# A diffusion layer with product-key experts on 8 cores: key rows gathered first, then value rows, a reciprocal moved behind fillers, and a final norm in halves

## The chip, the cores and the metric

The kernel runs on one Trainium2 chip, on all 8 of its cores, in one launch and in float32. Each core computes 64 of the 512 latent tokens and needs nothing from the others; cores share the chip's memory in pairs. The metric is the device time of the slowest core, in microseconds (us).

## The reference

One layer: adaLN modulation, neighbourhood attention and latent attention with gates, an output projection, then a product-key expert layer (PEER). The last part is the one that the change touches most:

```python
v1, i1 = lax.top_k(sc[:, :, 0], PEER_TOPK)
v2, i2 = lax.top_k(sc[:, :, 1], PEER_TOPK)
...
idx = jnp.take_along_axis(cand_i, pos, axis=-1)
gate = jax.nn.softmax(top_s, axis=-1).astype(h.dtype)
...
act = jax.nn.gelu(jnp.einsum('td,thkd->thk', hb, u[ib]), approximate=False)
return jnp.einsum('thk,thkd->td', gb * act, v[ib])
...
x = x + gt2 * _rms(_peer(h2, lp), lp['g_post_ffn'])
```

With 8 heads and 16 choices each, every token reads 128 rows of `peer_u` and 128 rows of `peer_v`, of 2048 floats. The reference's query norm of the latent attention is `_rms(cq, g_q) @ w_q_b`.

## The kernel before, in words

**Weights** come through a ring in SBUF (`w`). The list `UNITS` is the order in which SP loads them, mostly 1 MB at a time. Before each load SP waits until the units that held its place in the ring are used: by TensorE (semaphore `unit_done`, line 323) or by VectorE (`fill_used`, line 325). Two kinds of unit stand in the one list. TensorE's units (`ka`, `va`, `cq`, `gate`, `qb`, `wo`, `wq`, `gt2`, ...) are multiplied in their order. The 56 filler units (`ada2`, `gt2_dve`) belong to a matrix-vector product that VectorE does alone, 2048 columns at a time (`fill`, line 597), whenever its own program allows.

**The place of the reciprocal.** VectorE runs 12 + 3 + 12 + `FILL_CQ` = 47 filler units, then waits for the root of the query norm and takes its reciprocal (line 669), then goes on with filler units. The root (ScalarE, line 451) needs a small matmul (line 1018) that TensorE does behind `va` unit 4; TensorE then has four `gate` units (line 890) and `va` unit 5 (line 1028). In SP's list the order is: `va` 4, fillers 49 and 50, `gate` 0 to 3, fillers 51 and 52, `va` 5. The place of `gate` 2 in the ring is that of filler 48.

**The experts' rows.** POOL issues 64 gathers of `peer_u` and 64 of `peer_v` (line 348), each of 128 rows of 8 KB, one token's, into slots of SBUF: seven for keys (`u_slot`) and seven for values (`v_slot`), alternating, the values two tokens behind. The first four tokens' gathers come before POOL waits for TensorE's last `gt2` unit, whose ring space the other slots take. A key slot is free when both products of its token are done (`dot_ok`), a value slot when its token's rows are added (`pv_ok`).

**The token loop.** For each token TensorE spreads the token's activations over 128 partitions in two halves (`spread`: eight matmuls, lines 1304 and 1305), VectorE multiplies each half with the key rows and sums (line 847), and for each two tokens (`BATCH`) VectorE adds the halves (line 852), ScalarE takes the gelu (line 565) and VectorE writes two weights into the diagonal of `wz` (`weigh`, line 836). Three tokens behind, TensorE multiplies the value rows by `wz` and adds them up in two PSUM banks (`add_rows`, line 1314).

**The end.** ScalarE squares both banks and sums (line 567), TensorE adds the two halves of the partitions (line 1018), ScalarE takes the root (line 569, a table load in front of it), VectorE the reciprocal (line 870), the product with the gate (line 873) and the sum with `x1` (line 875), and SP stores the output (line 337). Each is one instruction over 1024 elements.

## Time and profile before

| | |
|---|---|
| median of 3 runs (lowest, highest) | 1200.85 us (1200.84, 1201.74) |
| the profiled execution | 1192.09 us |
| its span, the slowest core (3) | 1190.3 us |
| spans of the cores 0 to 7 | 1189.8, 1179.8, 1181.4, 1190.3, 1190.0, 1182.4, 1180.0, 1187.0 us |
| busy share TensorE, VectorE, ScalarE, POOL | 83%, 36%, 9%, 11% |
| moved by DMA | 376.45 MB, mean 316 GB/s |
| gathers (`software_dynamic` queue) | 134.25 MB |

The span runs from the core's first instruction to its last. The profile is of one execution, on its slowest core unless another is named. PE is TensorE's multiplying, PEld its loading of weights, DVE VectorE, ACT ScalarE, SPq the queue of SP; L847 is line 847 of the kernel. A share of DMA is the mean over 16 DMA engines and can read a little above 1. "Idle before <- X" is how long the engine had waited and what ended the wait. PEclk is TensorE's granted clock, 1.00 being 2.4 GHz and 0.50 being 1.2 GHz. Ends of matmuls are modelled.

### The profile page before, as it was taken

Reading aid. Unit: us, or ns where it says so; the run is one execution under the profiler, and the core shown is the slowest. Engines: PE = TensorE matmul, PEld = TensorE weight load, DVE = VectorE, ACT = ScalarE, POOL = GpSimd, SP = SyncE. Lnnn points to the kernel's source line nnn. Section 1 sums busy time; section 2 is a strip of 40 time slices with the busy share of each in tenths; the row PEclk is TensorE's granted clock in tenths of the full one; section 3 lists DMA queues with packets and bytes.
Section 4 is the critical chain, followed back from the end, with each engine's and each line's share of the span. In section 5 each row is a group of like instructions: output and inputs, shape, how many; then the busy total and the mean of one; then the engine's idle time right before and its main releaser. Section 6 shows DMA issues by size and latency. Waiting matters only on the chain.

```text
span 1190.3 us, 9895 instructions; the slowest of 8 cores (1179.8 to 1190.3 us)
## 1 busy us (share of the span) xinstructions
PE 993.3 (83%) x4025; PEld 432.1 (36%) x4025; DVE 428.0 (36%) x708; ACT 110.3 (9%) x236; POOL 128.2 (11%) x135
## 2 busy tenths in 40 slices
PE   0689899999999959999999977759777767777775
PEld 0333334554433313345466323124333323333332
DVE  4800175562233240231111102755434443344333
ACT  4211102000000100222111001100000000000001
POOL 2000000000000000000000000053233323232310
PEclk9878899888899979999999897868998998999998
DMA  9999998979869799799956999999999999999996
GB/s 277 343 340 332 294 342 297 310 289 323 325 253 341 282 297 324 271 331 346 334 203 232 328 347 346 343 305 342 344 329 338 343 334 336 344 332 338 342 334 242
DMA packets 55949, 376.45 MB, mean 316 GB/s; under 512 B 6736, under 2 KB 7648, under 8 KB 15072
## 3 DMA queue, kind: packets, MB, share of 16 engines
q1 hardware_dynamic: 35856, 239.89, 58.7%
q0 software_dynamic: 18464, 134.25, 33.0%
q10 hardware_dynamic: 1584, 1.68, 0.5%
q8 instruction: 32, 0.52, 0.2%
q14 instruction: 13, 0.11, 0.0%
HBM read 375.27 MB, written 0.52 MB: 316 GB/s over the span
## 4 chain that ended last, share of the span: by engine, by line
PE 52%; DMA 41%; DVE 3%; SPq 1%; ACT 1%; issue 1%; another core or an unknown queue 1%; POOL 0%; ACTq 0%; DVEq 0%
DMA u<-peer_u,idx 24%; PE ps L890 10%; PE ps L986 9%; PE ps L932 9%; PE ps L1028 7%; DMA w<-mod 5%; DMA v<-peer_v,idx 3%; DMA w<-va 3%; DMA w<-wq 2%; DMA w<-wo 2%; PE ps L1162 2%; DMA w<-gt 2%; PE ps L1192 2%; DVE u L847 2%; PE ps L1314 2%; PE ps L903 1%
## 5 line engine op out<-in xcount | busy, mean ns | idle before, releaser
L847 DVE SCALAR_TENSOR_TENSOR u<-u,ps 128x1024 f32<-128x1024 f32 x128 | 151.5, 1219 | 222.0 <-DMA u<-peer_u,idx 203.6
L1304 PE MATMUL ps<-h_hi,ident_r 128*128 128x512 f32 x256 | 124.1, 485 | 94.7 <-DVE u L847 93.7
L597 DVE SCALAR_TENSOR_TENSOR acc<-w,c,acc 128x2048 f32<-128x2048 f32 x56 | 131.5, 2349 | 130.7 <-DMA w<-ada 114.6
L348 POOL DMA_INDIRECT u<-peer_u,idx x64 | 60.0, 937 | 862.0 <-DVE idx L815 770.6
L1314 PE MATMUL ps<-v,wz 128*64 128x512 f32 x512 | 135.2, 653 | 3.9 <-DMA v<-peer_v,idx 3.4
L1304 PEld LDWEIGHTS ps<-h_hi,ident_r 128*128 128x128 f32 x256 | 53.0, 207 | 178.0 <-DVE u L847 167.5
L1305 PE MATMUL ps<-h_lo,ident_r 128*128 128x512 f32 x256 | 113.3, 443 | 0.0
L986 PE MATMUL ps<-x_kv,w 128*128 128x448 f32 x256 | 112.5, 606 | 0.0
L1028 PE MATMUL ps<-w,x_kv 128*128 128x512 f32 x192 | 93.0, 622 | 8.0 <-DMA w<-va 8.0
L890 PE MATMUL ps<-w,h_own 128*64 128x512 f32 (+1 forms) x384 | 87.4, 598 | 5.9 <-DMA w<-gate 5.8
L348 POOL DMA_INDIRECT v<-peer_v,idx x64 | 59.9, 937 | 157.1 <-PE ps L1314 151.4
L986 PEld LDWEIGHTS ps<-x_kv,w 128*128 128x128 f32 x256 | 54.0, 213 | 58.1 <-issue 58.1
L932 PE MATMUL ps<-w,x_kv 128*128 128x512 f32 (+1 forms) x128 | 70.7, 690 | 0.0
L1314 PEld LDWEIGHTS ps<-v,wz 128*64 128x64 f32 x512 | 35.7, 151 | 76.8 <-issue 76.7
L1305 PEld LDWEIGHTS ps<-h_lo,ident_r 128*128 128x128 f32 x256 | 54.6, 213 | 7.6
L1028 PEld LDWEIGHTS ps<-w,x_kv 128*128 128x128 f32 x192 | 34.6, 194 | 53.8 <-issue 43.6
L932 PE MATMUL ps<-w,x_rest 128*128 128x512 f32 (+1 forms) x96 | 53.4, 680 | 0.0
L890 PEld LDWEIGHTS ps<-w,h_own 128*64 128x64 f32 x384 | 26.5, 140 | 58.1 <-issue 48.7
L903 PE MATMUL ps<-w,csilu 128*32 128x256 f32 (+2 forms) x512 | 37.1, 444 | 11.0 <-DMA w<-mod 9.5
L565 ACT ACTIVATE eact<-dsum 128x2 f32<-128x2 f32 x32 | 6.5, 204 | 393.1 <-DVE dsum L852 381.1
L932 PEld LDWEIGHTS ps<-w,x_kv 128*128 128x128 f32 (+1 forms) x128 | 24.2, 203 | 41.7 <-issue 40.1
L890 PE MATMUL ps<-w,h2T 128*64 128x512 f32 x128 | 31.9, 652 | 2.1 <-DMA w<-wq 2.0
(241 smaller groups left out, 710.9 us busy)
## 6 DMA issues: line engine op xcount, KB each, us to landing
w<-ada SPq DMA_DIRECT2D x48, 1024.0 KB, 12.3
w<-gate SPq DMA_DIRECT2D x32, 1024.0 KB, 15.6
w<-mod SPq DMA_DIRECT2D x20, 1024.0 KB, 21.6
w<-wo SPq DMA_DIRECT2D x16, 1024.0 KB, 16.9
w<-wq SPq DMA_DIRECT2D x16, 1024.0 KB, 27.9
w<-mod SPq DMA_DIRECT2D x16, 768.0 KB, 12.7
w<-ka SPq DMA_DIRECT2D x8, 1024.0 KB, 11.1
w<-qa SPq DMA_DIRECT2D x8, 1024.0 KB, 9.1
```

Source lines behind the costliest of these rows:

```text
L348: pool.indirect_dma_start(slots[t % len(slots)][:, :], None, a[src], bass.IndirectOffsetOnAxis(ap=M.idx[:, t:t + 1], axis=0)).then_inc(ld[ ...
L597: dve.scalar_tensor_tensor(M.acc[:, section, :], M.w[:, PLACE[at]:PLACE[at] + D], M.c1[:, k:k + 1], M.acc[:, section, :], ALU.mult, ALU.ad ...
L847: dve.scalar_tensor_tensor(rows, rows, 1.0, psf[:, 512 * b:512 * b + 1024], ALU.mult, ALU.mult, accum_out=M.dots[:, t, j:j + 1]).then_inc( ...
L890: t = pe.matmul(ps[half(h), bank, 0:width], xT[:, k0 + k, :], w[:, k, h, :], start=first and k == 0, stop=last and k == n - 1)
L903: t = pe.matmul(ps[32 * q:32 * q + 32, 7, 0:n], M.csilu[:, 2 * k:2 * k + 32], w[:, kk, n * q:n * q + n], start=(k == 0), stop=(k == KD - 1))
L932: t = pe.matmul(ps[rows_of, c, :], x, w[:, i, :], start=(k == 0), stop=(k == KD - 1))
L986: t = pe.matmul(ps[:, K_BANKS[b % 2], 0:NKV], w[:, k, :], M.x_kv[:, k, :], start=(k == 0), stop=(k == KD - 1))
L1028: pe.matmul(ps[:, 1 + c, :], M.x_kv[:, k, P * c:P * c + P], w[:, k - k0, :], start=(k == 0), stop=(k == KD - 1))
L1162: pe.matmul(out, M.q_abs[:, s, r, :], M.ckvT[:, r, t0:t1], start=(r == 0), stop=False)
L1304: pe.matmul(out, pick, M.h2_hi[:, j, :], start=True, stop=False)
L1305: last = pe.matmul(out, pick, M.h2_lo[:, j, :], start=False, stop=True)
L1314: last = pe.matmul(ps[half(h), j, :], M.wz[:, t, :], v_slot[t % V_SLOTS][:, at:at + 512], start=(t == 0), stop=(t == OWN - 1))
```

## The change

It does four things. `FILL_CQ` goes from 20 to 23, so that 50 filler units stand ahead of the query norm's reciprocal. All 64 key gathers are issued first, then all 64 value gathers, through one set of fourteen slots (`row_slot`); the first seven come before the wait for the last `gt2` unit, and a value gather waits for a key product or, from the fifteenth on, for the rows added from its slot. The sum, gelu and weight are made token by token, the weight between the two products of the next token, and TensorE adds value rows only after the last token's spreading. The final norm is shared: ScalarE squares one PSUM bank while VectorE multiplies the other with the gate, then they change places; the root's table is loaded by a root of a constant ahead of the last rows; the two matmuls of the sum accumulate; the last product and the store are in halves.

```diff
-FILL_CQ = 20
+FILL_CQ = 23
...
-U_SLOTS = V_SLOTS = 7
+SLOTS = 14
 GT2_AT = 8
-BATCH = 2
...
-    N_EARLY = 4
-    for i in range(U_SLOTS):
-        region(slots_at[2 * i], (f"u{i}", [P, D], F32))
-        region(slots_at[2 * i + 1], (f"v{i}", [P, D], F32))
+    N_EARLY = 7
+    for i in range(SLOTS):
+        region(slots_at[i], (f"rows{i}", [P, D], F32))
...
-            sp.wait_ge(out_ok, 1)
-            sp.dma_start(a["out"], M.out[:, :, :]).then_inc(out_st, 16)
-            sp.wait_ge(out_st, 16)
+            for j in range(2):
+                sp.wait_ge(out_ok, j + 1)
+                sp.dma_start(a["out"][:, j, :], M.out[:, j, :]).then_inc(out_st, 16)
+            sp.wait_ge(out_st, 32)
...
-            for t in range(OWN + 2):
+            for t in range(OWN):
                 if t == N_EARLY:
                     pool.wait_ge(unit_done, done("gt2", GT2_UNITS - 1))
-                if t < OWN:
-                    if t >= U_SLOTS:
-                        pool.wait_ge(dot_ok, 2 * (t - U_SLOTS) + 2)
-                    gather(t, u_slot, u_ld, "peer_u")
-                if t >= 2:
-                    if t - 2 >= V_SLOTS:
-                        pool.wait_ge(pv_ok, t - 2 - V_SLOTS + 1)
-                    gather(t - 2, v_slot, v_ld, "peer_v")
+                if t >= SLOTS:
+                    pool.wait_ge(dot_ok, 2 * (t - SLOTS) + 2)
+                gather(t, "peer_u")
+            for t in range(OWN):
+                if t < SLOTS:
+                    pool.wait_ge(dot_ok, 2 * (OWN + t - SLOTS) + 2)
+                else:
+                    pool.wait_ge(pv_ok, t - SLOTS + 1)
+                gather(OWN + t, "peer_v")
...
-            for b in range(OWN // BATCH):
-                act.wait_ge(dsum_ok, b + 1)
-                ts = slice(BATCH * b, BATCH * b + BATCH)
-                act.activation(M.eact[:, ts], M.dsum[:, ts], ACT.Gelu).then_inc(gelu_ok, 1)
+            for t in range(OWN):
+                act.wait_ge(dsum_ok, t + 1)
+                act.activation(M.eact[:, t:t + 1], M.dsum[:, t:t + 1], ACT.Gelu).then_inc(gelu_ok, 1)
+            act.activation(M.root[:, 4:5], M.eps[:, 0:1], ACT.Sqrt)
             act.wait_ge(pv_ok, OWN)
-            act.activation(M.zn[:, :, :], ps[:, 0:2, :], ACT.Square, accum_out=M.ss[:, 3:4]).then_inc(sq_ready, 1)
+            for j, step in ((1, 0), (0, 1)):
+                if step:
+                    act.wait_ge(f_n, 1)
+                act.activation(M.h2[:, j, :], ps[:, j, :], ACT.Square, accum_out=M.ss[:, 3 + step:4 + step]).then_inc(sq_ready, 1)
...
+            dve.wait_ge(pv_ok, OWN)
+            dve.wait_ge(gate2_ok, 2)
+            for j in range(2):
+                if j:
+                    dve.wait_ge(sq_ready, 4)
+                dve.tensor_tensor(M.zn[:, j, :], ps[:, j, :], M.gate2[:, j, :], ALU.mult).then_inc(f_n, 1)
             dve.wait_ge(root_ok, 4)
             dve.reciprocal(M.rs[:, 3:4], M.root[:, 3:4]).then_inc(rs_ok, 1)
             dve.wait_ge(rs_ok, 4)
-            dve.wait_ge(gate2_ok, 2)
-            dve.scalar_tensor_tensor(M.zn[:, :, :], ps[:, 0:2, :], M.rs[:, 3:4], M.gate2[:, :, :], ALU.mult, ALU.mult).then_inc(f_n, 1)
-            dve.wait_ge(f_n, 1)
-            dve.tensor_tensor(M.out[:, :, :], M.x1[:, :, :], M.zn[:, :, :], ALU.add).then_inc(out_ok, 1)
+            dve.wait_ge(f_n, 2)
+            for j in range(2):
+                dve.scalar_tensor_tensor(M.out[:, j, :], M.zn[:, j, :], M.rs[:, 3:4], M.x1[:, j, :], ALU.mult, ALU.add).then_inc(out_ok, 1)
...
-                if t > BATCH:
-                    add_rows(t - BATCH - 1)
-            for t in range(OWN - BATCH - 1, OWN):
+            for t in range(OWN):
                 add_rows(t)
-            pe.wait_ge(sq_ready, 4)
-            square_sum(3, 2)
+            pe.wait_ge(sq_ready, 5)
+            for i in range(2):
+                t = pe.matmul(ps[:, 2, 0:1], M.halves[:, :], M.ss[:, 3 + i:4 + i], start=(i == 0), stop=(i == 1))
+            t.then_inc(ssum_mm, 1)
```

VectorE's instructions around the query norm's reciprocal, before (`acc<-w` is a filler unit, `roots` the semaphore of the root):

```order
L597 SCALAR_TENSOR_TENSOR acc<-w,c_57,acc 128x2048 [waits filler_added,w_loaded12]
L597 SCALAR_TENSOR_TENSOR acc<-w,c_57,acc 128x2048 [waits filler_added,w_loaded0]
L669 RECIPROCAL rs<-root 128x1 [waits roots]
L597 SCALAR_TENSOR_TENSOR acc<-w,c_57,acc 128x2048 [waits filler_added,w_loaded1]
L597 SCALAR_TENSOR_TENSOR acc<-w,c_57,acc 128x2048 [waits filler_added,w_loaded5]
L597 SCALAR_TENSOR_TENSOR acc<-w,c_57,acc 128x2048 [waits filler_added,w_loaded6]
L597 SCALAR_TENSOR_TENSOR acc<-w,c_57,acc 128x2048 [waits filler_added,w_loaded11]
```

and in the changed kernel:

```order
L598 SCALAR_TENSOR_TENSOR acc<-w,c_57,acc 128x2048 [waits filler_added,w_loaded12]
L598 SCALAR_TENSOR_TENSOR acc<-w,c_57,acc 128x2048 [waits filler_added,w_loaded0]
L598 SCALAR_TENSOR_TENSOR acc<-w,c_57,acc 128x2048 [waits filler_added,w_loaded1]
L598 SCALAR_TENSOR_TENSOR acc<-w,c_57,acc 128x2048 [waits filler_added,w_loaded5]
L598 SCALAR_TENSOR_TENSOR acc<-w,c_57,acc 128x2048 [waits filler_added,w_loaded6]
L670 RECIPROCAL rs<-root 128x1 [waits roots]
L598 SCALAR_TENSOR_TENSOR acc<-w,c_57,acc 128x2048 [waits filler_added,w_loaded11]
```

The three filler units with the semaphores `w_loaded1`, `5` and `6` (the 48th to the 50th) have moved ahead of the reciprocal.

POOL's first gathers, before (`u_...` and `v_...` are slots, `unit_done` the wait for the last `gt2` unit):

```order
L348 DMA u_159<-peer_u,idx 128x2048 [waits expert_rows_ready]
L348 DMA u_161<-peer_u,idx 128x2048
L348 DMA u_163<-peer_u,idx 128x2048
L348 DMA v_160<-peer_v,idx 128x2048
L348 DMA u_165<-peer_u,idx 128x2048
L348 DMA v_162<-peer_v,idx 128x2048
L348 DMA u_167<-peer_u,idx 128x2048 [waits unit_done]
L348 DMA v_164<-peer_v,idx 128x2048
```

and in the changed kernel:

```order
L345 DMA rows_159<-peer_u,idx 128x2048 [waits expert_rows_ready]
L345 DMA rows_160<-peer_u,idx 128x2048
L345 DMA rows_161<-peer_u,idx 128x2048
L345 DMA rows_162<-peer_u,idx 128x2048
L345 DMA rows_163<-peer_u,idx 128x2048
L345 DMA rows_164<-peer_u,idx 128x2048
L345 DMA rows_165<-peer_u,idx 128x2048
L345 DMA rows_166<-peer_u,idx 128x2048 [waits unit_done]
```

All of them are key rows now, and the wait has moved one gather back.

VectorE's last instructions, before:

```order
L852 TENSOR_TENSOR dsum<-dots 128x2 [waits dots_ready]
L836 TENSOR_TENSOR wz<-eact,gateT 128x2 [waits gelu_ready]
L870 RECIPROCAL rs<-root 128x1 [waits roots]
L873 SCALAR_TENSOR_TENSOR zn<-ps,rs,gate_117 128x1024 [waits gate2_ready,rs_ready]
L875 TENSOR_TENSOR out<-x_124,zn 128x1024 [waits ffn_normed]
```

and in the changed kernel:

```order
L851 TENSOR_TENSOR dsum<-dots 128x1 [waits dots_ready]
L835 TENSOR_TENSOR wz<-eact,gateT 128x1 [waits gelu_ready]
L871 TENSOR_TENSOR zn<-ps,gate_117 128x512 [waits gate2_ready,rows_added]
L871 TENSOR_TENSOR zn<-ps,gate_117 128x512 [waits row_squares]
L873 RECIPROCAL rs<-root 128x1 [waits roots]
L877 SCALAR_TENSOR_TENSOR out<-zn,rs,x_124 128x512 [waits ffn_normed,rs_ready]
L877 SCALAR_TENSOR_TENSOR out<-zn,rs,x_124 128x512
```

The product with the gate now stands ahead of the reciprocal, in halves, and the last product has the reciprocal and the sum in one.

## Rows read from the trace of the kernel before

**Rows 1.** The page's 40 slices of 29.8 us, tenths of DMA busy.

```profile
DMA  9999998979869799799956999999999999999996
```

**Rows 2.** Waits, SP's in 300 to 560 us, others in 350 to 600: total, times, longest.

```profile
SPq L325 <- DVE acc L597: 34.8, 7, 17.8
...
DVE rs L669 <- ACT root L451: 21.9, 1, 21.9
PE ps L1028 <- DMA w<-va: 8.0, 3, 7.5
```

**Rows 3.** Windows, core 3: length, busy PE, PEld, DVE, ACT, POOL, PEclk, DMA share, GB/s.

```profile
405.00:410.00 5.00, 5.00 (x16) 1.81 (x16) 0.00 (x0) 0.00 (x0) 0.00 (x0) 1.00 0.94 393
410.00:415.00 5.00, 5.00 (x22) 1.93 (x22) 0.52 (x2) 0.58 (x2) 0.00 (x0) 1.00 0.05 21
415.00:420.00 5.00, 2.73 (x14) 0.70 (x10) 4.79 (x3) 0.26 (x1) 0.00 (x0) 1.00 0.18 43
...
425.00:430.00 5.00, 4.33 (x14) 0.81 (x10) 0.00 (x0) 0.00 (x0) 0.00 (x0) 0.73 1.01 318
```

**Rows 4.** The same windows, core 2.

```profile
405.00:410.00 5.00, 5.00 (x22) 1.96 (x22) 1.45 (x2) 0.84 (x2) 0.00 (x0) 1.00 0.03 11
410.00:415.00 5.00, 1.81 (x10) 0.35 (x6) 4.79 (x3) 0.00 (x0) 0.00 (x0) 1.00 0.54 193
415.00:420.00 5.00, 4.09 (x12) 1.01 (x14) 0.90 (x1) 0.00 (x0) 0.00 (x0) 0.71 1.02 431
```

**Rows 5.** DMA issues of 397.5 to 398 us: size, us to landing.

```profile
w<-gt_dve SPq DMA_DIRECT2D x1, 1024.0 KB, 8.8
```

**Rows 6.** Timeline, 414 to 442 us: start, length, instructions, idle before.

```profile
414.07 3.65 PE L890 MATMUL ps<-w,h_own 128*64 128x512 f32 x16
...
414.56 7.26 DVE L597 SCALAR_TENSOR_TENSOR acc<-w,c,acc 128x2048 f32<-128x2048 f32 x3
...
436.89 5.04 PE L1028 MATMUL ps<-w,x_kv 128*128 128x512 f32 x6 [7.48 <-DMA w<-va]
```

**Rows 7.** Windows of core 3, and one piece of the chain (start, us, what).

```profile
500.00:600.00 100.00, 98.50 (x475) 48.48 (x468) 22.02 (x60) 22.69 (x51) 0.00 (x0) 1.00 0.96 328
600.00:700.00 100.00, 99.52 (x542) 51.34 (x542) 14.01 (x22) 7.62 (x11) 0.00 (x0) 0.94 0.77 262
...
683.92 23.88 DMA w<-wo
```

**Rows 8.** The gathers: window, costliest group of the page, timeline of POOL.

```profile
785.00:1178.00 393.00, 294.97 (x1017) 132.51 (x1017) 166.64 (x327) 6.52 (x32) 115.46 (x124) 0.90 0.99 339
...
L847 DVE SCALAR_TENSOR_TENSOR u<-u,ps 128x1024 f32<-128x1024 f32 x128 | 151.5, 1219 | 222.0 <-DMA u<-peer_u,idx 203.6
...
780.71 0.94 POOL L348 DMA_INDIRECT u<-peer_u,idx  x1 [0.27 <-issue]
```

**Rows 9.** Value matmuls (timeline), and a spreading matmul in the chain.

```profile
807.09 3.36 PE L1314 MATMUL ps<-v,wz 128*64 128x512 f32 x8
812.40 1.94 PE L1314 MATMUL ps<-v,wz 128*64 128x512 f32 x8
...
806.30 0.43 PE ps L1304
```

**Rows 10.** Timeline of the end.

```profile
1174.62 7.07 PE L1314 MATMUL ps<-v,wz 128*64 128x512 f32 x24 [2.22 <-DMA v<-peer_v,idx]
...
1181.73 1.02 ACT L567 ACTIVATE zn<-ps 128x1024 f32<-128x1024 f32 x1 [6.89 <-PE ps L1314]
...
1182.86 1.28 ACT L569 ACT_TABLE_LOAD   x1
...
1182.90 0.38 PE L1018 MATMUL ps<-ss,halves 128*128 128x1 f32 x2 [1.21 <-ACT zn L567]
...
1187.22 0.35 SPq L337 DMA_DIRECT2D out<-out  x1
```

**Rows 11.** Window in the last landing.

```profile
1178.00:1179.00 1.00, 1.00 (x6) 0.39 (x4) 0.00 (x0) 0.00 (x0) 0.00 (x0) 0.69 0.14 57
```

More of the change, by code:

```diff
@@ L249, in build @@
     slots_at = [acc_at + 8192 * i for i in range(4)] + [ckv_at + 8192 * i for i in range(3)] + [ring + 8192 * i for i in range(7)]
-    assert len(slots_at) >= U_SLOTS + V_SLOTS
-    N_EARLY = 4
-    for i in range(U_SLOTS):
-        region(slots_at[2 * i], (f"u{i}", [P, D], F32))
-        region(slots_at[2 * i + 1], (f"v{i}", [P, D], F32))
-    u_slot = [m[f"u{i}"] for i in range(U_SLOTS)]
-    v_slot = [m[f"v{i}"] for i in range(V_SLOTS)]
+    assert len(slots_at) >= SLOTS
+    N_EARLY = 7
+    for i in range(SLOTS):
+        region(slots_at[i], (f"rows{i}", [P, D], F32))
+    row_slot = [m[f"rows{i}"] for i in range(SLOTS)]
     M = type("M", (), m)
@@ L264, in build @@
     unit_done = sem("unit_done")
-    u_ld = [sem(f"u_rows_loaded{i}") for i in range(U_SLOTS)]
-    v_ld = [sem(f"v_rows_loaded{i}") for i in range(V_SLOTS)]
+    r_ld = [sem(f"rows_loaded{i}") for i in range(SLOTS)]
     x_ld = [sem(f"x_loaded{g}") for g in range(MOD_GROUPS)]
@@ L346, in _, with gather @@
             pool.dma_start(M.acc[0:1, 0:3, :].rearrange("p s n -> p (s n)"), a["b_ada2"]).then_inc(acc_ld, 16)
-            def gather(t, slots, ld, src):
-                pool.indirect_dma_start(slots[t % len(slots)][:, :], None, a[src],
-                                        bass.IndirectOffsetOnAxis(ap=M.idx[:, t:t + 1], axis=0)
-                                        ).then_inc(ld[t % len(slots)], 16)
+            def gather(n, src):
+                pool.indirect_dma_start(row_slot[n % SLOTS][:, :], None, a[src],
+                                        bass.IndirectOffsetOnAxis(ap=M.idx[:, n % OWN:n % OWN + 1], axis=0)
+                                        ).then_inc(r_ld[n % SLOTS], 16)
             pool.wait_ge(idx_ok, 1)
-            for t in range(OWN + 2):
+            for t in range(OWN):
                 if t == N_EARLY:
                     pool.wait_ge(unit_done, done("gt2", GT2_UNITS - 1))
-                if t < OWN:
-                    if t >= U_SLOTS:
-                        pool.wait_ge(dot_ok, 2 * (t - U_SLOTS) + 2)
-                    gather(t, u_slot, u_ld, "peer_u")
-                if t >= 2:
-                    if t - 2 >= V_SLOTS:
-                        pool.wait_ge(pv_ok, t - 2 - V_SLOTS + 1)
-                    gather(t - 2, v_slot, v_ld, "peer_v")
+                if t >= SLOTS:
[7 more added lines that the diff above has]
+                gather(OWN + t, "peer_v")
         @block.scalar
@@ L840, in _ @@
             for t in range(OWN):
-                dve.wait_ge(u_ld[t % U_SLOTS], 16 * (t // U_SLOTS + 1))
+                dve.wait_ge(r_ld[t % SLOTS], 16 * (t // SLOTS + 1))
                 for j in range(2):
@@ L845, in _ @@
                     b = 4 + 2 * (n % BC_SLOTS)
-                    rows = u_slot[t % U_SLOTS][:, 1024 * j:1024 * j + 1024]
+                    rows = row_slot[t % SLOTS][:, 1024 * j:1024 * j + 1024]
                     dve.scalar_tensor_tensor(rows, rows, 1.0, psf[:, 512 * b:512 * b + 1024], ALU.mult, ALU.mult,
                                              accum_out=M.dots[:, t, j:j + 1]).then_inc(dot_ok, 1)
-                if t % BATCH == BATCH - 1:
-                    dve.wait_ge(dot_ok, 2 * t + 2)
-                    ts = slice(t - BATCH + 1, t + 1)
-                    dve.tensor_tensor(M.dsum[:, ts], M.dots[:, ts, 0], M.dots[:, ts, 1], ALU.add).then_inc(dsum_ok, 1)
-                if t % BATCH == 0 and t:
-                    weigh(t // BATCH - 1)
+                    if t and j == 0:
+                        weigh(t - 1)
+                dve.wait_ge(dot_ok, 2 * t + 2)
+                dve.tensor_tensor(M.dsum[:, t:t + 1], M.dots[:, t, 0:1], M.dots[:, t, 1:2], ALU.add).then_inc(dsum_ok, 1)
                 if t == GT2_AT:
@@ L1308, in add_rows @@
             def add_rows(t):
-                pe.wait_ge(wz_ok, t // BATCH + 1)
-                pe.wait_ge(v_ld[t % V_SLOTS], 16 * (t // V_SLOTS + 1))
+                pe.wait_ge(wz_ok, t + 1)
+                n = OWN + t
+                pe.wait_ge(r_ld[n % SLOTS], 16 * (n // SLOTS + 1))
                 for j in range(2):
@@ L1313, in add_rows @@
                         at = 1024 * j + 512 * h
-                        last = pe.matmul(ps[half(h), j, :], M.wz[:, t, :], v_slot[t % V_SLOTS][:, at:at + 512],
+                        last = pe.matmul(ps[half(h), j, :], M.wz[:, t, :], row_slot[n % SLOTS][:, at:at + 512],
                                          start=(t == 0), stop=(t == OWN - 1))
```

10 lines of the change are left out of this document (4 added, 6 removed).

## The prediction, made before the changed kernel was run

> **What bounds the kernel now.** I read the 40 slices first, then the chain that ended last, then the waits in the stretches where DMA was not full. The slices show the DMA engines at nine tenths or more in most of the span [rows 1]. From 785 to 1178 us the gathers of key and value rows keep them at 0.99 and 339 GB/s [rows 8]: 128 gathers of 1.05 MB at that rate are 395 us, 3.09 us each. That stretch gets no shorter unless fewer bytes move, and the change moves the same bytes. What can be won lies ahead of it, if it starts earlier, or behind it.
>
> Ahead of it there is one hole. VectorE waits 21.9 us for the query norm's root, with the 48th to 50th filler units behind that wait; the loader SP waits up to 17.8 us for VectorE's fillers, and TensorE then waits up to 7.5 us for the weight unit va [rows 2]. The hole is plain in DMA: 0.05 busy in 410 to 415 us and 0.18 in 415 to 420, between full stretches [rows 3]. Afterwards TensorE is the bound: 98.5% and 99.5% busy in 500 to 700 us, while DMA has 0.96 and 0.77; at 683.9 us the chain passes to the loads of wo, and from there it is DMA's [rows 7].
>
> **The filler units.** Three more filler units, 2.4 us each (three in 7.26) [rows 6], come ahead of the wait. The last of them is issued at 397.6 and lands 8.8 us later, at 406.4 [rows 5]; with its own 2.4 us VectorE is through at 408.9. The reciprocal runs at 414.5 now, just before the fillers that start at 414.56 [rows 6], so it is not made late: 5.6 us to spare. What stood behind it is freed: the third gate unit reuses the ring place of the 48th filler and the fourth queues behind it on SP; they can go out at about 399 and 400 us in place of 417, and the loads after them follow at TensorE's pace. DMA then stays full. The hole costs this core 5 x 0.95 + 5 x 0.82 = 8.9 us of its engines. Against this stands that its rate was raised by its neighbour's hole: 393 GB/s in 405 to 410, when core 2 moved 11, and core 2 had 431 while core 3 had 43 [rows 3, 4]. So I count bytes. From 405 to 436.9 us, when TensorE gets va(5) [rows 6], this core moves 5 x (393 + 21 + 43) + 16.9 x 318 = 7.66 MB [rows 3]; the last of these rows stands for all of 420 to 436.9. At 339 GB/s that takes 22.6 us, so va(5) would land at 427.6, 9.3 us earlier; at 318, 24.1 us, 7.8 earlier. I take 8.6, between the two. The ends: for both cores of the pair together, 15 us at 2 x 339 would be 10.2 MB and they move 5 x (404 + 214 + 474) = 5.5 MB [rows 3, 4], a loss of 6.9 us, the low end. If TensorE also keeps its high clock at va(5), whose first six matmuls took 5.04 us [rows 6] against about half that at the high clock, 2 us come on top of 9.3: 11.3. I don't take that, because TensorE would still idle there: its four gates start at 414.07 and two of them take 3.65 us [rows 6], so they end at about 421.4.
>
> Everything after this waits for TensorE, or for the ring places that it frees, so the shift should arrive whole at the first gather. The cover to lose would be a new wait of TensorE for DMA between 450 and 684 us; its 99% says that none is near.
>
> **The gathers.** The same 128 gathers by the same POOL instruction, 14 in flight in both versions, seven ahead of the last gt2 unit in place of six: no bytes, no time. POOL needs 0.94 + 0.27 us a gather [rows 8], DMA 3.09. In the key half VectorE needs two products of 1.22 [rows 8], a sum and a weight of one column each, some 0.2 apiece by my estimate: 2.9 us a token, under 3.09. TensorE needs eight spreading matmuls of 0.43 at the low clock [rows 9], half that at the high: 3.4 or 1.7. Even at 3.4 it falls behind by 0.3 x 64 = 20 us, and fourteen slots are 43 us of cover; DMA starves from about 3.8 us a token. This also hides the doubled small instructions (64 gelus and weights in place of 32); without the cover they would cost about 0.3 us a token. In the value half TensorE has one burst a token, 1.94 us at 2.4 GHz and 3.36 at 1.2 [rows 9]. I take nothing; bounds 1% of 395 us to either side, since no row has one table alone.
>
> **The end.** The last three bursts ran back to back, 1174.62 to 1181.7, while the data had ceased by about 1178.3 [rows 10, 11]. With only bursts left to do, TensorE should start the last one when it lands: 1178.3 + 1.94 to 3.36 gives 1180.2 to 1181.7. I take 0.5 us gained; ends 1.5 gained, 1 lost.
>
> From the last matmul to the store's issue at 1187.22 it was 5.5 us [rows 10]. Now: half a square with the reading of its sum, 0.8 (the whole took 1.02 + 0.2), beside VectorE's half product; the second half square 0.8; the small matmul 0.4 [rows 10]; root and reciprocal 0.5 (what is left of the 5.5 after square 1.2, table load 1.3 and two products of some 1.22 as in [rows 8]); the last product in two halves of 0.65: 3.8 us. Gain 1.7. Within it, the old root stood behind a table load, from 1182.86 for 1.28 us, while its matmul was done at 1183.28: 0.86 [rows 10]. The change has a root of a constant pull that load ahead of the last rows. The Trainium skill (ScalarE: Activation LUTs, "What ACT_TABLE_LOAD costs") counts 2.66 us for such a switch, a drain included; the row shows 1.28 and nothing before it. By the page 1.4 us more would be won.
>
> The store took from 1187.22 to the span's end at 1190.3: 3.1 us for 0.52 MB, of which half is 0.8 us at 339 GB/s. Only the second half counts now: I take 0.6 saved, with 0 as the other end if two stores cost one more completion.
>
> **Sum.** -8.6 - 0.5 - 1.7 - 0.6 = -11.4 us. The profiled execution took 1192.09 us; the median of the runs is 1200.85, 0.7% above it, with the same program, so I apply the difference to it: **1189.4 us**. About 2.4 us (0.2%) is what a measurement can tell from no change.
>
> **Rivals.**
> 1. *The hole is shared.* A core's idle time is partly its neighbour's gain: 431 beside 43 [rows 3, 4]. If that is all there is to win, it is 6.9 us and not 8.6: 1191.1. The Trainium skill (HBM Reference, "Specifications (TRN2)") has a core alone at some 425 GB/s and each of two at some 358; the rows agree with 431 and 339. 14%.
> 2. *The hole moves.* The ring finds its next blocked unit, TensorE is as late at 450 us as before, and only the end is won: -2.8, 1198.0. For it: DMA has 0.77 in 600 to 700 us, so the ring does block [rows 7]. Against: that is beneath a TensorE which is 99.5% busy, so it costs nothing. 10%.
> 4. *One table at a time streams worse.* Sixty-four gathers of one table, then sixty-four of the other, on all cores: 2.9% less than 339 GB/s cancels everything; 5% less is +21 - 11.4, 1210. No row speaks for it. 5%; as much again for a gain of a per cent, 1185.5.
>
> **Numbers.** My case 61%, 1185 to 1193; rival 1 14%, within it; rival 2 10%, faster by 0.23%, so half of it counts as the same; rivals 3 and 4 10%, one part of them cancelling only; a faster gather 5%. From 1184 to 1198 takes in all but the slow ones, the worst of rival 2 and a little below. Faster 0.84, same 0.08, slower 0.08.
>
> **What would show it.** DMA's share near 1 in 405 to 420 us; no wait of SP for VectorE near 17 us; the reciprocal still at about 414.5, after a wait of some 6 us in place of 21.9; va(5)'s first matmul at about 428; the first gather 8 to 9 us earlier. A gather stretch of 393 us at 339 GB/s, with VectorE waiting for rows at each key. TensorE's clock in the value half near 0.9 and its last burst within 0.3 us of the last landing. No table load after the last rows, 3.8 us from the last matmul to the second store's issue. I am wrong if DMA has a new hole of several us between 420 and 684, if the gathers' rate changes by over 1%, or if TensorE has bursts left when the last rows land.

## The result, and the profile after

| | before | after |
|---|---|---|
| median, same chip | 1201.3 us | 1193.7 us (4 runs) |
| lowest, highest | 1200.84, 1203.09 | 1191.33, 1260.79 |
| ratio, 95% interval | | 0.9926, 0.9899 to 0.9953 |
| the profiled execution, its span | [shown above] | 1191.33 us, 1189.4 us (core 6) |
| spans of the cores 0 to 7 | [shown above] | 1164.4, 1160.9, 1161.8, 1165.1, 1155.6, 1161.4, 1189.4, 1182.6 us |

The change gains 7.6 us by the medians and 8.9 us by the ratio; 11.4 were forecast. The profiled execution shows at once that one number cannot tell the story: six cores end by about 1165 us, and two, a pair, at 1183 and 1189. The ratio leaves out runs that one disturbed die made longer.

**The hole is gone.** The page's slices of the changed kernel, now the slowest core 6 (tenths of granted clock, tenths of DMA, GB/s in 29.7 us each; of before: [rows 1]):

```profile
PEclk9889888888999989999999997767889999999999
DMA  9999997887999999799956999989999999999996
GB/s 278 343 337 339 332 322 250 280 313 247 330 304 321 343 345 319 252 325 347 344 191 243 327 346 348 327 302 334 345 332 337 344 333 342 340 336 341 340 331 250
```

Waits of the changed kernel, core 6, 380 to 470 us (total, times, longest), which answer to [rows 2]:

```profile
PEld ps L1030 <- DMA w<-va: 11.2, 3, 8.1
...
PE ps L1030 <- DMA w<-va: 9.0, 3, 7.2
...
DVE rs L670 <- ACT root L449: 4.9, 1, 4.9
```

Its windows, in the columns of [rows 3]:

```profile
405.00:410.00 5.00, 4.12 (x15) 1.40 (x12) 0.37 (x1) 0.58 (x2) 0.00 (x0) 1.00 1.00 349
410.00:415.00 5.00, 5.00 (x14) 1.98 (x15) 3.63 (x2) 0.00 (x0) 0.00 (x0) 1.00 1.02 346
415.00:420.00 5.00, 5.00 (x18) 1.72 (x16) 0.70 (x1) 0.00 (x0) 0.00 (x0) 1.00 1.01 351
```

And its timeline from the reciprocal to `va` unit 5 (start, length, instruction, idle before), with SP's four gate loads first:

```profile
403.50 2.49 SPq L322 DMA_DIRECT2D w<-gate  x4
...
420.63 0.16 DVE L670 RECIPROCAL rs<-root 128x1 f32<-128x1 f32 x1 [4.93 <-ACT root L449]
...
434.53 4.89 PE L1030 MATMUL ps<-w,x_kv 128*128 128x512 f32 x6 [7.21 <-DMA w<-va]
```

SP issues the four gates in 2.5 us, one behind the other; VectorE waits 4.9 us for the root in place of 21.9, DMA is full throughout, and `va` unit 5 follows the reciprocal by 13.9 us in place of 22.4 [rows 6]. TensorE still waits 7.2 us there, on a full DMA.

**The gathers.** Windows of core 6 in the key half and the value half, and the page's groups of the key products and the value matmuls (for [rows 8]):

```profile
785.00:880.00 95.00, 80.25 (x249) 48.81 (x248) 83.50 (x186) 5.99 (x30) 35.77 (x39) 0.78 0.99 337
880.00:980.00 100.00, 76.92 (x258) 43.72 (x258) 83.20 (x192) 6.59 (x33) 30.26 (x33) 0.99 1.00 336
980.00:1080.00 100.00, 61.44 (x254) 18.95 (x254) 5.36 (x13) 1.89 (x4) 30.71 (x33) 1.00 0.99 340
1080.00:1180.00 100.00, 63.30 (x264) 18.66 (x260) 0.00 (x0) 0.00 (x0) 18.78 (x20) 1.00 0.98 337
```

```profile
L1317 PE MATMUL ps<-rows,wz 128*64 128x512 f32 x512 | 124.0, 601 | 74.6 <-DMA rows<-peer_v,idx 74.6
...
L846 DVE SCALAR_TENSOR_TENSOR rows<-rows,ps 128x1024 f32<-128x1024 f32 x128 | 155.6, 1218 | 26.9 <-DMA rows<-peer_u,idx 21.4
```

In the key half (the first two windows) VectorE is 83% to 88% busy, some 2.6 to 2.7 us of the 3.09 a token where the prediction counted 2.9, and its waits for rows are short, 21.4 us in all for 64 tokens: the margin is thin. DMA never feels it, at 336 to 340 GB/s in all four windows. In the value half (the last two) TensorE's clock is 1.00, and it waits for each of the 64 tokens, 74.6 us in all.

**The end.** The timeline of core 6 (for [rows 10]), weight loads left out:

```profile
1178.44 1.94 PE L1317 MATMUL ps<-rows,wz 128*64 128x512 f32 x8 [0.56 <-DMA rows<-peer_v,idx]
...
1180.90 1.94 PE L1317 MATMUL ps<-rows,wz 128*64 128x512 f32 x8 [0.52 <-DMA rows<-peer_v,idx]
1182.87 0.60 ACT L568 ACTIVATE h<-ps 128x512 f32<-128x512 f32 x1 [195.10 <-PE ps L1317]
1182.87 1.41 DVE L871 TENSOR_TENSOR zn<-ps,gate 128x512 f32<-128x512 f32 x2 [196.43 <-PE ps L1317]
...
1183.60 0.60 ACT L568 ACTIVATE h<-ps 128x512 f32<-128x512 f32 x1
...
1184.34 0.61 PE L1339 MATMUL ps<-ss,halves 128*128 128x1 f32 x4 [1.50 <-ACT h L568]
1184.98 0.26 ACT L570 ACTIVATE root<-ps,eps 128x1 f32<-128x1 f32 x1 [0.70 <-PE ps L1339]
1185.28 0.16 DVE L873 RECIPROCAL rs<-root 128x1 f32<-128x1 f32 x1 [0.99 <-ACT root L570]
1185.48 1.42 DVE L877 SCALAR_TENSOR_TENSOR out<-zn,rs,x 128x512 f32<-128x512 f32 x2
1186.26 1.00 SPq L334 DMA_DIRECT2D out<-out  x2
```

No table load stands behind the last rows. From the last matmul's end, 1182.84, to the second product's end, 1186.90, it is 4.1 us (5.5 before), and from the last matmul to the span's end 6.6 us (8.6 before).

**What the prediction had not looked at.** The stretch from 150 to 350 us is the same code in both kernels. The windows of core 6 there, then two of core 3, then one of core 3 of the kernel before:

```profile
150.00:200.00 50.00, 50.00 (x126) 18.22 (x125) 26.44 (x13) 7.46 (x19) 0.00 (x0) 0.81 0.93 300
200.00:250.00 50.00, 50.00 (x131) 24.25 (x129) 27.85 (x15) 2.78 (x4) 0.00 (x0) 0.81 0.84 281
250.00:300.00 50.00, 50.00 (x124) 23.74 (x123) 20.54 (x12) 3.32 (x5) 0.00 (x0) 0.81 0.82 266
300.00:350.00 50.00, 50.00 (x152) 20.94 (x151) 16.46 (x7) 2.23 (x4) 0.00 (x0) 0.97 0.99 328
```

```profile
200.00:250.00 50.00, 49.18 (x148) 25.82 (x147) 31.09 (x16) 5.57 (x8) 0.00 (x0) 1.00 1.00 338
250.00:300.00 50.00, 49.96 (x152) 22.48 (x151) 16.25 (x7) 1.64 (x3) 0.00 (x0) 1.00 1.00 337
```

```profile
200.00:250.00 50.00, 50.00 (x147) 25.48 (x144) 31.68 (x17) 5.03 (x7) 0.00 (x0) 0.89 0.85 297
```

With the clock at 1.00 DMA is full there, 338 GB/s, and TensorE 98% to 100% busy; with a flat 0.81 TensorE is the bound, at 100% busy, and DMA falls to 266 to 300. Cores 0 to 5 reach the reciprocal at 391.0 to 394.7 us, cores 6 and 7 at 420.6 and 417.1, so three windows at 0.81 cost about 26 us; in the profile of before all eight cores had 0.86 to 0.94 in 150 to 350 us and came at 405.7 to 414.5. This is larger than the whole change, and the question for the experiments is whether the change has a hand in it.

### The profile page after: what moved, and what is told of

Same layout as the page of the kernel before. It is cut to its first block, busy times and chain, and to the rows that moved or that the text cites. A ratio compares the mean times of both kernels' runs of the same rounds, so it can differ in the third digit from the quotient of the medians.

```text
span 1189.4 us, 10002 instructions; the slowest of 8 cores (1155.6 to 1189.4 us)
## 1 busy us (share of the span) xinstructions
PE 977.5 (82%) x4027; PEld 429.7 (36%) x4027; DVE 435.2 (37%) x774; ACT 117.2 (10%) x271; POOL 128.5 (11%) x135
## 4 chain that ended last, share of the span: by engine, by line
PE 47%; DMA 45%; DVE 4%; SPq 1%; issue 1%; ACT 1%; POOL 1%; DVEq 0%; POOLq 0%
DMA rows<-peer_v,idx 17%; DMA rows<-peer_u,idx 12%; PE ps L892 10%; PE ps L988 10%; PE ps L934 6%; PE ps L1030 6%; DMA w<-mod 5%; DMA w<-va 4%; DMA w<-wo 2%; DMA w<-wq 2%; DMA w<-ckv 2%; PE ps L1164 2%; PE ps L1194 2%; DVE rows L846 1%; PE ps L1033 1%
## 5 line engine op out<-in xcount | busy, mean ns | idle before, releaser
L1317 PE MATMUL ps<-rows,wz 128*64 128x512 f32 x512 | 124.0, 601 | 74.6 <-DMA rows<-peer_v,idx 74.6
L846 DVE SCALAR_TENSOR_TENSOR rows<-rows,ps 128x1024 f32<-128x1024 f32 x128 | 155.6, 1218 | 26.9 <-DMA rows<-peer_u,idx 21.4
L345 POOL DMA_INDIRECT rows<-peer_u,idx x64 | 60.2, 940 | 874.1 <-DVE idx L816 770.0
L1306 PE MATMUL ps<-h_hi,ident_r 128*128 128x512 f32 x256 | 121.7, 475 | 39.6 <-DVE rows L846 38.4
L1307 PE MATMUL ps<-h_lo,ident_r 128*128 128x512 f32 x256 | 107.9, 421 | 0.0
L1317 PEld LDWEIGHTS ps<-rows,wz 128*64 128x64 f32 x512 | 36.6, 136 | 161.5 <-issue 161.5
L345 POOL DMA_INDIRECT rows<-peer_v,idx x64 | 60.1, 939 | 138.8 <-PE ps L1317 104.5
L934 PEld LDWEIGHTS ps<-w,x_kv 128*128 128x128 f32 (+1 forms) x128 | 24.0, 201 | 42.9 <-issue 39.3
L892 PE MATMUL ps<-w,yT 128*64 128x512 f32 x128 | 29.6, 599 | 8.1 <-DMA w<-wo 8.1
```

The lines of the kernel that those rows point to most:

```text
L345: pool.indirect_dma_start(row_slot[n % SLOTS][:, :], None, a[src], bass.IndirectOffsetOnAxis(ap=M.idx[:, n % OWN:n % OWN + 1], axis=0)).th ...
L846: dve.scalar_tensor_tensor(rows, rows, 1.0, psf[:, 512 * b:512 * b + 1024], ALU.mult, ALU.mult, accum_out=M.dots[:, t, j:j + 1]).then_inc( ...
L892: t = pe.matmul(ps[half(h), bank, 0:width], xT[:, k0 + k, :], w[:, k, h, :], start=first and k == 0, stop=last and k == n - 1)
L934: t = pe.matmul(ps[rows_of, c, :], x, w[:, i, :], start=(k == 0), stop=(k == KD - 1))
L1306: pe.matmul(out, pick, M.h2_hi[:, j, :], start=True, stop=False)
L1307: last = pe.matmul(out, pick, M.h2_lo[:, j, :], start=False, stop=True)
```

## The experiments

Twelve runs followed, four on each of three chips. I read four stretches in each profile, on all eight cores, since each lies between fixed instructions and so does not care when its core arrives: **A** from the query norm's reciprocal to the first copy of the scaled rows (`cqT`, behind `va` 5), **B** from there to the copy of the gathers' indices, **C** from there to the last value matmul's end, **D** from there to the span's end. Means over the eight cores, with the least and the largest for A; the ratio is given with its interval where there is one.

| kernel | A | B | C | D | median, us | before there | ratio |
|---|---|---|---|---|---|---|---|
| before (profile shown above) | 37.2 (34.1 to 39.3) | 325.3 | 404.1 | 8.6 | | | |
| after (profile shown above) | 30.1 (28.7 to 31.4) | 327.1 | 404.8 | 6.5 | 1193.7 | 1201.3 | 0.9926 (0.9899 to 0.9953) |
| e1 the change | 30.1 (29.4 to 31.7) | 332.9* | 404.5 | 6.5 | 1193.57 | 1200.84 | 0.9939 (0.9901 to 0.9977) |
| e2 fillers only | 29.9 (29.0 to 30.5) | 326.2 | 404.9 | 8.6 | 1195.81 | 1200.84 | 0.9952 (0.9929 to 0.9976) |
| e3 without the fillers | 37.5 (34.0 to 39.8) | 325.9 | 403.9 | 6.5 | 1197.45 | 1200.84 | 0.9930 (0.9892 to 0.9969) |
| e4 norm only | 37.6 (35.2 to 40.1) | 325.9 | 404.2 | 6.5 | 1197.96 | 1200.84 | 0.9942 (0.9901 to 0.9983) |
| e5 gathers only | 37.8 (34.3 to 40.0) | 326.7 | 404.8 | 8.6 | 1203.97 | 1204.03 | 0.9839 (0.9782 to 0.9896) |
| e6 fillers and norm | 30.1 (28.6 to 31.3) | 327.8 | 405.9 | 6.6 | 1208.77 | 1204.03 | |
| e7 53 fillers | 10.8 (9.8 to 11.5) | 327.0 | 405.2 | 6.6 | 1220.83 | 1204.03 | |
| e8 48 fillers, nothing else | 30.2 (29.5 to 32.0) | 333.4* | 406.2 | 8.6 | 1196.77 | 1204.03 | 0.9961 (0.9913 to 1.0008) |
| e9 the change, 48 fillers | 29.5 (27.8 to 31.7) | 333.3* | 405.1 | 6.6 | 1191.28 | 1176.38 | 0.9902 (0.9849 to 0.9955) |
| e10 the change again | 30.0 (29.2 to 30.8) | 326.9 | 405.6 | 6.6 | 1167.21 | 1176.38 | 0.9913 (0.9876 to 0.9949) |
| e11 fillers and norm again | 29.5 (28.9 to 30.1) | 327.0 | 405.6 | 6.5 | 1191.28 | 1176.38 | |
| e12 without the early root | 30.4 (29.1 to 31.6) | 327.2 | 405.3 | 7.2 | 1168.01 | 1176.38 | 0.9920 (0.9867 to 0.9973) |

(*) On cores 6 and 7 the granted clock was 0.80 to 0.85 on the mean of 400 to 500 us and 0.81 to 0.86 in 500 to 600, and B is 351 to 354 us there; the other six have 324 to 329.

The medians alone would mislead: e9 has 1191.28 beside a before of 1176.38 and yet a ratio under 1, since in five of its seven runs some pair was slowed by its clock. The medians of e6, e7 and e11 stand on six runs each, more than half of them with such a pair. The ratios do not tell the parts apart either: e3 and e4, in which A to D find a gain of 2 us, have 0.9930 and 0.9942 where the whole change has 0.9939 on the same chip, and e5's 0.9839 leans on three of its 12 runs, two of them near 1178 us where before had none. So A to D decide it. A second measure is the mean span of the cores whose pair ended below 1179 us, over all runs of a kernel on one chip: on the second chip 1172.8 us for before, 1172.1 in e5, 1165.7 in e8 and 1163.3 in e6; on the third 1170.2 for before, 1161.7 in e10 and 1161.2 in e11.

**e1, the change once more.** No edit.

> The whole change again, beside the kernel before on one chip. By my sum 11.4 us under before. After the first profile the theory is in two parts: the code gains 10 to 11 us on every core between the query norm and the end, and TensorE's granted clock in 150 to 350 us, where no line differs, moves each core by a further -20 to +6 us. Theory A (the clock pattern is a matter of the chip and the run): before and this kernel show the same mixture of patterns on this chip, pairs at 1.00, at 0.81 or in between, and the medians differ by about 11 us once like is compared with like. Theory B (the change brings the pattern about): only this kernel has cores at 1.00 in 150 to 350 us, and before has about 0.88 on all eight.

It gave 0.9939, and medians 7.3 us apart where about 11 was expected. The clock in 150 to 200 us was 0.81 on every core of all four kernels of that chip: afterwards 0.93 and 1.00 on some pairs (reciprocal at 403 to 409 us), 0.81 up to 300 on others (416 to 422), up to 350 on one (434 and 438). The first two patterns stand in all four kernels of that chip, with the change, with parts of it, and in e4, which has only its end, some 800 us later. So these patterns of 150 to 350 us need no line of the change. For 400 to 600 us that is not shown, and the record points the other way. A flat 0.81 there stands on one pair in three of the ten profiles with the hole closed (e1, e8, e9) and in none of the four with it open (before, e3, e4, e5). Of the runs, 17 of 74 with the hole closed took between 1208 and 1255 us, about two such delays of 26 us, and 6 of 111 with it open. Whether a TensorE that waits less there is slowed more often was not tried.

**e2, fillers alone.**

```diff
-FILL_CQ = 20
+FILL_CQ = 23
```

> Before with 50 filler units ahead of the reciprocal in place of 47, nothing else. By my sum -8.6 us (7.8 to 9.3): from the reciprocal to the first scaling of the transposed query (the step behind va unit 5) 30 us in place of 38.7 on core 3, DMA near 1 in 405 to 420 us, the last part unchanged. Rival 2 (the hole moves): the same 38.7, or the gain gone by the first gather, and the total within 1 us of before.

A falls from 37.2 us in the profile of before, and 37.5 and 37.6 on this chip (e3, e4), to 29.9 us on the mean, on its largest from 39.3 to 30.5. The fillers alone close the hole.

**e3, the change without the fillers.**

```diff
-FILL_CQ = 23
+FILL_CQ = 20
```

> The change with 47 filler units ahead of the reciprocal as before: gathers, token-wise weights and final norm changed, fillers not. By my sum -2.8 us against before; after the first profile -2.0 (norm and store), as the distance from the first index to the last value matmul was 403 to 406 us in both. If fillers and the rest add, e2 and this together give the whole. The hole of 0.05 and 0.18 in DMA is back. Under theory B, if it is the gathers' order or anything late that sets the clock, cores at 1.00 in 150 to 350 us still appear here; if it is the fillers, they don't.

A is back at 37.5, and D stays at 6.5.

**e4, the norm alone.** The kernel before with the change's lines of the final norm and the store, no other.

> Before with the final norm and the store alone of the change. From the last value matmul to the span's end 6.6 us in place of 8.6: -2.0 us. Rival: that the two stores cost a completion each, which would leave 7.2 us or more. The last three bursts of value matmuls still run back to back, since the gathers are in the old order.

D is 6.5 us in place of 8.6 on each core, all else as before: 2.0 us.

**e5, the gathers alone.** The change, with the first edit and the norm taken back.

```diff
-FILL_CQ = 23
+FILL_CQ = 20
...
-            for j in range(2):
-                sp.wait_ge(out_ok, j + 1)
-                sp.dma_start(a["out"][:, j, :], M.out[:, j, :]).then_inc(out_st, 16)
-            sp.wait_ge(out_st, 32)
+            sp.wait_ge(out_ok, 1)
+            sp.dma_start(a["out"], M.out[:, :, :]).then_inc(out_st, 16)
+            sp.wait_ge(out_st, 16)
```

> The kernel before with the new order of the gathers and the token-by-token weights alone (47 fillers ahead of the reciprocal, old final norm). Theory (the gathers are worth nothing): from the index copy to the last value matmul 403 to 406 us as before, DMA 0.99 to 1.00 and 320 to 342 GB/s all the way, the hole of DMA back (35 to 40 us from reciprocal to its scaled rows); slowest usual span level about 1200, ratio 0.999 to 1.001. Rival (the new order carries part of the gain, through TensorE's clock or a shorter last burst): index copy to last value matmul 402 or less, the level 1 to 2 us lower. Rival on the other side: the separate bursts cost, +1 to +4 us in that stretch.

C is 404.8. Over all kernels the old order has 404.1, 404.9, 404.2, 405.9, 406.2 and 405.6 us in C (mean 405.2), the new one 404.5, 403.9, 404.8, 404.8, 405.2, 405.1, 405.6 and 405.3 (mean 404.9; the 404.8s are the changed kernel's first profile and e5). With the hole closed alone it is 405.7 in the old order and 405.1 in the new, with the hole open 404.2 and 404.4. The order of the gathers and the weights token by token are worth nothing that these profiles can tell, under 1 us. The kernel's medians agree, 1203.97 beside 1204.03; its ratio does not, for the reason above. The hole is seen on it from SP's side, core 0, in the timeline and in a window:

```profile
375.51 21.49 SPq L322 DMA_DIRECT2D w<-gate  x4
```

```profile
390.00:395.00 5.00, 5.00 (x20) 1.88 (x20) 1.31 (x2) 0.84 (x2) 0.00 (x0) 1.00 0.01 3
```

The group of four gate loads spans 21.49 us because the third waits for a ring place; with the change it was 2.49.

**e6 and e11, fillers and norm, the gathers in the old order.** The kernel before with the edits of e2 and e4.

> The kernel before with 50 fillers and the new final norm, gathers in the old order. Theory: the whole gain of the change, so the same slowest usual level as the whole change (about 1191), 29 to 31 us from reciprocal to scaled rows, 6.6 us from last matmul to end; ratio like the whole change within 0.2%. Rival (the gather order carries 1 to 2 us): level 1192 to 1193. Rival (it costs that much): level 1189 to 1190.

> 50 fillers and the new norm, the gathers in the old order. Theory (the gathers are worth nothing): from index copy to the end within 1 us of the whole change on cores of the same pattern, ratio within 0.3% of the whole change's. Rival (the new order lengthens or shortens that stretch): a difference of over 1 us that all cores show.

A is 30.1 and 29.5, D 6.6 and 6.5, C 405.9 and 405.6 where the change had 405.6 on the chip of e11. Where no pair was slowed e11 took 1166.13 us, and e10 1165.91 to 1168.22. Fillers and final norm are the whole gain. The level that was expected for e6 (1191) was not met as such: its runs lie at 1167, 1169, 1195 and above 1222, by the clocks.

**e7, 53 fillers.**

```diff
-FILL_CQ = 23
+FILL_CQ = 26
```

> The change with 53 fillers ahead of the reciprocal in place of 50. Theory (the price of the move is zero only while the reciprocal is not made late): fillers 51 and 52 are loaded behind four gates and the 53rd needs a ring place that a gate frees, so VectorE comes to the reciprocal some 15 to 30 us after the root; the scaled rows are needed only behind va 5, so what the move costs is what of this reaches beyond that: 0 to +6 us on the level of about 1191. DMA shows no hole before va 5; if there is a cost, TensorE waits between va 5 and the transposes of the scaled rows. Rival (more fillers ahead is always at least as good): level 1191 or lower.

On core 0, the reciprocal, the matmuls of `va` 5, and ScalarE's wait for the reciprocal (timeline, then waits of 330 to 470 us):

```profile
409.21 5.49 PE L1030 MATMUL ps<-w,x_kv 128*128 128x512 f32 x6 [8.49 <-DMA w<-va]
...
414.74 0.16 DVE L670 RECIPROCAL rs<-root 128x1 f32<-128x1 f32 x1
```

```profile
ACT cqn L451 <- DVE rs L670: 20.9, 1, 20.9
```

The reciprocal comes 21 us late, with no idle time before it, and it is not missed until the transposes behind `va` 5. Core by core the scaled rows are at 423.2 to 427.3 us on cores 0 to 5, and in e6, same chip and same clock, at 421.5 to 425.8: 1.6 us later on the mean (425.0 against 423.4). `va` 5 itself starts at 409.21, where e10 has 407.33 and e8 405.76 on their core 0. Three units more cost 1 to 2 us at the scaled rows, at the low end of what was expected. The spans of those six cores, 1164.4 us on the mean beside 1163.8, do not tell it from the scatter; nothing is gained.

**e8, 48 fillers and nothing else.**

```diff
-FILL_CQ = 20
+FILL_CQ = 21
```

> The kernel before with 48 fillers ahead of the reciprocal, one more than before. Theory (ring places): the 48th filler's place is the third gate's, so gates 3 and 4 go out at once, but the 49th and 50th still stand behind the wait, and what their places hold (va 5, and the filler units loaded behind the gates) comes late: a part of the gain, 30 to 38 us from reciprocal to scaled rows, level 1194 to 1199. Rival (the one place is all that blocked): the whole 8.7 us, level 1193.5 as with 50 fillers. Rival (the blocked unit is only the next one): nothing, 35 to 40 us and level 1200.

My theory fell here, and its first rival holds. A is 30.2 us: one filler unit does all that three do, and the mean span of the undisturbed cores falls from 1172.8 to 1165.7 us. The ratio's interval takes in 1 and does not decide it. Its core 0, SP's gate loads, the reciprocal, and a window:

```profile
375.28 2.70 SPq L326 DMA_DIRECT2D w<-gate  x4
...
393.05 0.17 DVE L669 RECIPROCAL rs<-root 128x1 f32<-128x1 f32 x1 [19.24 <-ACT root L451]
```

```profile
395.00:400.00 5.00, 4.74 (x24) 1.29 (x18) 3.14 (x3) 0.00 (x0) 0.00 (x0) 1.00 0.94 338
```

VectorE still waits 19.24 us for the root, and it costs nothing, since no load waits behind it that is needed soon: the wait was never the price, the one ring place behind it was.

**e9, the change with 48 fillers.** The change with `FILL_CQ = 21`.

> The change with 48 fillers ahead of the reciprocal in place of 50. Theory (the ring place of the 48th filler is all that blocked): 29 to 31 us from reciprocal to scaled rows as with 50, level and ratio as the whole change within 0.2%. Rival (the 49th and 50th matter once the rest is in place): 31 to 35 us, 1 to 5 us slower.

A is 29.5; its two runs without a slowed pair took 1165.29 and 1166.57 us, beside the change's 1165.91 to 1168.22. The same kernel, as far as this can be measured.

**e10, the change on the third chip.** No edit.

> The change once more, on the same chip as the three below, since the run of 50 fillers with the new norm alone fell on another chip and its times scattered. Expected: on cores with clock 1.00 in 150 to 350 us the reciprocal at 392 to 395, scaled rows 29 to 31 us later, span 1163 to 1166; on cores with 0.81 there the reciprocal later by 8 us for about every 50 us at 0.81. Median time 0.992 to 0.996 of before, as the pairs of cores fall. Rival (the change itself sets which pairs slow down): the pattern differs from that of 50 fillers with the norm alone, run after run.

This is the cleanest reading of all. No pair was slowed in its four runs: 1165.91 to 1168.22 us, median 1167.2. The ratio, 0.9913, is just under the 0.992 to 0.996 that were expected. Eight of before's eleven kept all cores under 1180 too, 1174.98 to 1177.95, median 1176.1. The change is worth **8.9 us** on the slowest core. By single cores, over the pairs that ended below 1179 us, the mean span is 1161.7 with the change and 1170.2 without: 8.5 us.

**e12, no early root.**

```diff
-            act.activation(M.root[:, 4:5], M.eps[:, 0:1], ACT.Sqrt)
             act.wait_ge(pv_ok, OWN)
```

> The change without the root of a constant that pulls ScalarE's table load ahead of the last rows. The load then stands between the squares and the root. The row of before has the load at 1.28 us, of which 0.86 lay behind the matmul it had to wait for. Theory (1.28 us and no drain, begun when the second square is done, beside the small matmul): last matmul to end 0.6 to 1.0 us longer than the 6.6 of the change. Rival (the table stays loaded, so no load appears): 6.6 us as before. The Trainium skill (ScalarE: Activation LUTs, 'What ACT_TABLE_LOAD costs') counts 2.66 us for a switch; by it alone 1.9 to 2.4 us longer.

Core 0's timeline:

```profile
1158.25 0.19 ACT L567 ACTIVATION_READ_ACCUMULATOR h<-ps 128x1 f32 x1
1158.46 1.28 ACT L569 ACT_TABLE_LOAD   x1
...
1158.49 0.61 PE L1338 MATMUL ps<-ss,halves 128*128 128x1 f32 x4 [1.50 <-ACT h L567]
1159.75 0.26 ACT L569 ACTIVATE root<-ps,eps 128x1 f32<-128x1 f32 x1
```

The load is back, 1.28 us, and half of it lies beside the small matmul; D grows from 6.56 to 7.16 us on the mean, by 0.6 on each core's own reading. No drain is to be seen ahead of it: it starts 0.02 us after the reading of the sum ends. The Trainium skill (ScalarE: Activation LUTs, "What ACT_TABLE_LOAD costs") has 1.28 us for the load and some 1.38 us for a drain; the first agrees, the second does not show here.

## Why the prediction was right, and where it was off

The time, 1189.4 us for a measured 1193.7, lay in the outer range of 1184 to 1198, a little above the 1185 to 1193 of "my case". The mechanism of the largest term was found before the run. The absolute time is partly luck: the same kernel takes 1167.2 us on the third chip, so the gain tests the prediction, and not the level. By its steps:

- **The fillers, -8.6.** Right in its mechanism, 1.1 too large. On the slower core of a pair A went from between 38.6 and 39.3 us to between 29.7 and 31.4, and on the mean core it fell by 7.5 us where 8.6 were taken. The reciprocal was not made late (5 us of wait left, 6 forecast), and `va` 5 follows it by 13.9 us; the forecast of 427.6 to 428.3 after 414.5 was 13.1 to 13.8. Of the three units only the 48th was needed (e8). The prediction had named that unit's ring place, but not asked whether the other two were needed.
- **Rival 1, the hole is shared.** Half true, in a way I had not put. In the kernel before one core of each pair has the deeper hole and an A of 38.6 to 39.3, while its neighbour runs faster meanwhile, 34 to 36.5. The mean core gains 7.1 to 7.7, near the rival's 6.9, and the slower one of a pair 7.2 to 9.6 (before to after, e5 to e6). The metric is the slowest core, so the full figure counts.
- **"Everything after this waits for TensorE, so the shift should arrive whole."** Nearly. In stretch B the means of the ten profiles with the hole closed, over the cores with no slow clock there, are 326.2 to 327.8 us, and of the four with it open 325.3 to 326.7: about 1 us is given back, though the two ranges touch. C too has 405.3 us on the mean with it closed and 404.2 with it open, which may be another. In the profiles of before and after, B is longer by 1.8 us, and 1.1 of them lie between the first row maximum of the latent attention and the square behind `wo`, 138.6 us on the mean and now 139.7, where at the end the loads of `wo` bound [rows 7]; 0.9 lie behind it. The three parts of B up to there are the same on nearly all cores, 43.7, 6.4 and 67.4 us. Why the loads take longer was not tried.
- **The gathers, 0.** Right, to under 1 us of 405 (e5, e6, e11). DMA stayed at 336 to 340 GB/s through a key half in which VectorE had some 0.4 us a token to spare. How much of this the fourteen slots did was not tried.
- **The last burst, -0.5.** This step failed. It took the last rows as there for TensorE when DMA fell silent. Windows of both kernels around that moment, after (core 6) and before (core 3), show otherwise:

```profile
1179.00:1179.50 0.50, 0.50 (x6) 0.24 (x4) 0.00 (x0) 0.00 (x0) 0.00 (x0) 1.00 0.20 82
1179.50:1180.00 0.50, 0.50 (x5) 0.00 (x0) 0.00 (x0) 0.00 (x0) 0.00 (x0) 1.00 0.04 16
```

```profile
1178.00:1178.50 0.50, 0.50 (x4) 0.16 (x2) 0.00 (x0) 0.00 (x0) 0.00 (x0) 0.50 0.24 98
1178.50:1179.00 0.50, 0.50 (x6) 0.22 (x4) 0.00 (x0) 0.00 (x0) 0.00 (x0) 0.87 0.04 16
```

  In the changed kernel DMA is down to 0.04 at 1179.5, and the burst that waits for these rows starts at 1180.90, 1.4 us on. Before, it was down at 1178.5 and the last of the three bursts began at about 1181.7 - 1.94 = 1179.8, 1.3 us on. It already started as soon behind the end of the data as in the changed kernel, so nothing was left to win; what the step had wrong is that rows can be used when DMA falls silent. The Trainium skill (DMA: Bandwidth & Descriptors, "Anatomy of one DMA — SWDGE (gpsimd) path") puts most of a transfer's fixed 2 us behind its last byte, until the write is confirmed and the semaphore counts; the 1.3 and 1.4 us agree in kind.
- **The norm, -1.7, and the store, -0.6.** -1.4 and -0.6 in the profile after, together -2.0 in the means of all nine profiles with the whole of it (8.6 to 6.5 or 6.6). The norm was sized 0.3 too high: the small matmul, now two with their weights, took 0.61 for 0.38. The table load's share was put at 0.86; e12 has 0.6, since the small matmuls beside it take 0.61 now and not 0.38.
- **Rival 3, TensorE at its low clock in the value half.** It fell: 1.00 granted, each burst 1.94 us, with waits of 0.5 to 2.2 us between them [rows 9, 11]. **Rivals 2 and 4** fell as well.
- **The first gather 8 to 9 us earlier.** Not so on the slowest core: 778.77 us for 779.4. This reading compares two clock patterns and says nothing of the change; from the reciprocal to the index copy it is 357.4 us for 364.2.

The sum by what was measured, for a mean core: -7.5 (A) + 1.0 (B) + 0 (C) - 2.0 (D) = -8.5 us. The spans of undisturbed cores give 8.5 on the third chip (e10) and 9.5 on the second (e6), so that this sum comes out at 8.5 too is in part luck: if the 1.1 us of C are real, the sum is -7.4. The size was 2.5 us too large on the slowest core (8.9 for 11.4) and 2.9 on the mean core: 1.1 in A, 1.0 in B, 0.5 in the last burst, 0.3 in the norm. From there to the 7.6 us of the medians, one thing more is at work that no term had: the time of a run is set by the slowest pair of cores, and which pair is slow, and by how much, changes from run to run with TensorE's clock. In 150 to 350 us this happens in code that the change does not touch; in 400 to 600 us, where it moved the work, a part of it may be the change's own price.

## What to carry to other kernels

A long wait of an engine costs nothing by itself. Ask which buffer place is held behind it and who loads into that; here one unit, the 48th, moved ahead of the wait gave 7.5 us on the mean core, the next two nothing, and three more nothing either or a small loss. Where cores share memory and the slowest one counts, compare stretches between fixed instructions on all cores before the medians, since a clock that is drawn per run can be worth more than the edit.
